# Where batches of modulation weights, gate rows and one inverse root stand in their queues: a two-layer hybrid encoder step on one core

### What does this kernel compute?

```python
def modulate(x, c, norm_g, w_mod, b_mod):
    mod = jax.nn.silu(c) @ w_mod + b_mod
    shift, scale, gate = jnp.split(mod, 3, axis=-1)
    h = rms_norm(x, norm_g) * (1 + scale[:, None, :]) + shift[:, None, :]
    return h, gate[:, None, :]
...
    for l in range(DEPTH):
        h, gate = modulate(x, c, norm_g[l], w_mod[l], b_mod[l])
        if l % 2 == 0:      # gMLP heads and RetNet heads, one output projection
            y, S, va = even_mixer(h, pos, ret_state[i], ret_blk, w_in_e[i], ...)
        else:               # gated linear attention (GLA)
            y, S = odd_mixer(h, gla_state[i], gla_blk, w_in_o[i], ...)
        x = x + gate * y
    return rms_norm(x, final_g), ...
```

### What was edited?

1. **Batches behind later granules.** A table `BEHIND` says behind which granule of SP's queue each batch stands: two granules later than before, and at the last place behind the last granule. What a batch waits for and where PE uses it stay as they were.
2. **Gate rows of the edge panels.** They get buffers of their own (`edge_g`, over buffers that are free by then) and a semaphore of their own (`edge_in`), and POOL issues them after panel 0's adds, ahead of the rows of panel 1. In GLA's last panels the load of `final_g` (1 MB) moves there too.
3. **Gate rows of RetNet's last panel 0.** POOL issues them right behind the last head's root, ahead of its first two state stores and without waiting for `yb_full`.
4. **Last GLA head.** POOL's root stands ahead of the last two state stores; DVE multiplies two of the three gate tiles (which frees `acc`) while it waits for the root, ahead of scaling `onc`.
5. **Turning y.** In GLA's last panel 0 PE transposes the last head's output after granule 1 in place of granule 0. ACT and DVE do one split more ahead of their part of it there; in RetNet's last panel 0 DVE does its part one split earlier.

```diff
+BEHIND = {n: [] for n in range(N_GM)}
+for h in range(A_HEADS):
+    for p in range(3):
+        for q in IN_HEAD[h][p]:
+            for b in range(NBATCH):
+                BEHIND[(h // 2) * (N_GM // 2) + 24 * (h % 2) + 8 * p + 2 * b + 3].append((q, b))
+for ph in range(2):
+    for i in range(8):
+        BEHIND[min(ph * (N_GM // 2) + 48 + 2 * i + 3, N_GM - 1)].append((IN_OUT[ph][i // 4], i % 4))
...
+        edge_g = {"rt": carve(7312, 2, W), "gl": carve(5140, 2, W)}
...
                 sp.dma_start(main_raw(n), src).then_inc(main_in[main_slot(n)], 16)
+                for q, b in BEHIND[n]:
+                    load_batch(q, b)
...
                 for t in range(NT):
 
                     pool.wait_ge(acc_out[t], ai + 1 + LEAD)
                     xs = x[:, t, bass.ds(pn * W, W)]
                     pool.tensor_tensor(xs, xs, out_tmp[kind][:, t, :], ALU.add).then_inc(s["x_added"], 1)
+                if kind != "gm" and before and not behind:
+                    pool.wait_ge(s["up_done"], 2 * N_RT if kind == "rt" else 2 * (N_RT + CH_GL * C_HEADS))
+                    pool.wait_ge(s["pst_out"], 16 * (B_HEADS if kind == "rt" else B_HEADS + C_HEADS))
+                    gate_rows(edge_g[kind], 3, s["edge_in"])
+                    if kind == "gl":
+                        pool.dma_start(fin_g, a["final_g"].partition_broadcast(P)).then_inc(s["fg_in"], 16)
...
                 for c in range(CH_GL):
+                    if c == CH_GL - 2 and isinstance(h, int) and h == C_HEADS - 1:
+                        rsqrt(h + (4 + A_HEADS + B_HEADS))
                     st_store(gla_piece, gla_s[0], h, c, h * CH_GL + (N_RT + c), 2)
...
                     if ends and c == CH_GL - 2:
-                        sample_norm(lambda: (update(c), update(c + 1)))
+                        def gated(t0, t1):
+                            silu(h * NT + Z_GL, lambda t: wc[t], lambda t: acc[:, t, :], t0, t1)
+
+                        sample_norm(lambda: (update(c), update(c + 1), gated(0, 2)))
+                        gated(2, 3)
+                        dve.drain()
                         for t in range(NT):
-                            silu(h * NT + Z_GL, lambda t: wc[t], lambda t: acc[:, t, :], t, t + 1)
-                            dve.drain()
                             dve.tensor_tensor(onc[:, t, :], onc[:, t, :], wc[t], ALU.mult).then_inc(s["y_done"], 1)
...
                     elif before:
-                        if g == 0:
+                        if g == 1:
                             turn_out(before, 0, True)
                             turn_out(before, 2, True)
```

More of the change, by code:

```diff
@@ L214, in build @@
             gl_const lrw_in lrw_hi lrw_done lrT_full ones_done lrT_hi lrT_done gkw_in gkw_hi gkw_done gk_full gk_ln
-            gk_done rp_done op_done dif_done exp_done dec_done lev_used kt_full kt_done fg_in final_done y_out""".split()
+            gk_done rp_done op_done dif_done exp_done dec_done lev_used kt_full kt_done edge_in fg_in final_done y_out""".split()
         s = {n: sem(n) for n in names}
@@ L584, in out, with gate_rows @@
                 layer = int(kind == "gl")
-                def gate_rows(g):
+                def gate_rows(g, pn, landed):
                     pool.dma_start(g[:, 0, :], gate_dram[layer, 0, bass.ds(pn * W, W)].partition_broadcast(P))\
-                        .then_inc(s["g_in"], 16)
+                        .then_inc(landed, 16)
                     pool.dma_start(g[:, 1, :], gate_dram[layer, 1:NC9, bass.ds(pn * W, W)]
                                    .rearrange("b (o n) -> b o n", o=1).to_broadcast([NB, LS, W]))\
-                        .then_inc(s["g_in"], 16)
+                        .then_inc(landed, 16)
+                if edge:
+                    return
                 gates = 3 if kind == "gm" and pn == 0 else 4 if layer == 0 else 8
@@ L599, in out @@
                 if not (kind == "rt" and before and not behind):
[L600 to L605, removed]
+                    gate_rows(out_g["last rt" if kind == "rt" and not behind else kind], pn, s["g_in"])
                 for t in range(NT):
@@ L675, in ret @@
                 rsqrt(h + (2 + A_HEADS))
-                for c in range(2):
-                    st_store(ret_piece, ret_s[0], h, c, h * CH_RT + c, 4)
                 if isinstance(h, int) and h == B_HEADS - 1:
[L679 to L684, removed]
                     g = out_g["last rt"]
@@ L688, in ret @@
                                    .rearrange("b (o n) -> b o n", o=1).to_broadcast([NB, LS, W])).then_inc(s["g_in"], 16)
+                for c in range(2):
+                    st_store(ret_piece, ret_s[0], h, c, h * CH_RT + c, 4)
+                if not (isinstance(h, int) and h == B_HEADS - 1):
+                    pool.wait_ge(s["o_done"], h * NT + NT + LEAD)
+                    products(ai + 2, onb, lambda t: wb[:, t, :])
                 for c in range(2, CH_RT):
@@ L894, in out @@
                     ret_state(before)
+                split(r, 1)
                 if kind != "rt" and before:
@@ L897, in out @@
                     turned(before, 2, True)
-                split(r, 1)
                 split(r, 2)
@@ L1335, in edge_tile @@
                 if t == 0:
-                    dve.wait_ge(s["g_in"], oi * 32 + 32)
+                    dve.wait_ge(s["edge_in"], 32 if kind == "rt" else 64)
                 acc_ready(dve, t, ai, r)
@@ L1339, in edge_tile @@
                 at_least(dve, s["x_added"], oi * NT + LEAD)
-                dve.tensor_tensor(tmp, acc[:, t, :], out_g[kind if kind == "gl" else "last rt"][:, t // 2, :], ALU.mult)\
+                dve.tensor_tensor(tmp, acc[:, t, :], edge_g[kind][:, t // 2, :], ALU.mult)\
                    .then_inc(acc_out[t], 1)
@@ L1391, in out @@
                         ret_update(before, 1)
+                    split(r, 1)
+                    if before:
+                        turned(before, 0, True)
                     if kind != "rt" and before:
-                        turned(before, 0, True)
                         turned(before, 2, True)
-                    split(r, 1)
                     split(r, 2)
-                    if kind == "rt" and before:
-                        turned(before, 0, True)
                     split(r, 3)
```

10 lines of the change are left out of this document (2 added, 8 removed).

### Where does the old version spend its time?

How to read it: one execution, slowest core, us unless ns; L and a number is a source line. 1 busy time by engine, 2 the same in 40 slices (tenths; PEclk the granted TensorE clock), 3 DMA queues, 4 the chain that set the end, 5 groups by cost and what they waited for, 6 DMA issues and landing times.

```text
span 2812.4 us, 36726 instructions
## 1 busy us (share of the span) xinstructions
PE 2717.4 (97%) x13329; PEld 2069.8 (74%) x13329; DVE 1276.6 (45%) x1864; ACT 890.4 (32%) x1255; POOL 523.1 (19%) x622
## 2 busy tenths in 40 slices
PE   6999999999999999999998999999999999999997
PEld 3666666776688888888877867787778877786866
DVE  2324333333345555445455454644645463544545
ACT  1412222222233232232322534333434334423421
POOL 2201021000301111311104120231212120231112
PEclk9999999999999999999999999999999999999999
DMA  9856666666655555455545254655555464655454
GB/s 378 291 204 242 220 208 203 220 225 205 209 166 176 171 172 172 154 168 169 175 124 164 85 200 144 229 160 163 175 188 178 129 214 147 204 148 194 150 187 134
DMA packets 297093, 523.44 MB, mean 186 GB/s; under 512 B 26649, under 2 KB 125097, under 8 KB 296425
## 3 DMA queue, kind: packets, MB, share of 16 engines
q1 hardware_dynamic: 256882, 389.17, 42.1%
q0 software_dynamic: 40064, 132.31, 13.8%
HBM read 460.40 MB, written 60.96 MB: 185 GB/s over the span
## 4 chain that ended last, share of the span: by engine, by line
PE 85%; DMA 5%; issue 3%; DVE 2%; POOL 2%; ACT 1%; DVEq 0%; SPq 0%; POOLq 0%; ACTq 0%
PE acc L1684 72%; PE turn L1684 5%; PE mixed L1684 4%; PE scores L1684 4%; DMA raw<-in_w_out_e 1%; DMA raw<-in_w_in_e 1%; DMA work<-gate_rows 1%; DMA state<-in_w_mod 1%; DMA work<-in_w_mod 1%; POOL work L557 1%; ACT whi L777 1%; PE turn L1832 1%; DVE state L1639 0%; POOL out L649 0%; POOL small L521 0%
## 5 line engine op out<-in xcount | busy, mean ns | idle before, releaser
L1684 PE MATMUL acc<-whi,hT_hi 128*128 128x512 f32 x2496 | 998.0, 400 | 11.7 <-DVE work L1354 4.7
L1684 PE MATMUL acc<-whi,hT_lo 128*128 128x512 f32 x2496 | 976.2, 391 | 0.0
L1684 PE MATMUL acc<-wlo,hT_hi 128*128 128x512 f32 x2496 | 975.2, 391 | 0.0
L1110 DVE TENSOR_TENSOR wlo<-raw,whi 128x1024 fp32r<-128x1024 f32 x413 | 523.0, 1275 | 605.7 <-ACT whi L763 604.7
L763 ACT ACTIVATE whi<-raw 128x1024 fp32r<-128x1024 f32 x413 | 435.6, 1058 | 932.7 <-PE acc L1684 927.9
L1684 PEld LDWEIGHTS acc<-whi,hT_hi 128*128 128x128 f32 x2496 | 470.3, 188 | 178.0 <-issue 61.8
L1684 PEld LDWEIGHTS acc<-whi,hT_lo 128*128 128x128 f32 x2496 | 470.2, 188 | 101.3
L1684 PEld LDWEIGHTS acc<-wlo,hT_hi 128*128 128x128 f32 x2496 | 471.0, 189 | 91.6
L1121 DVE TENSOR_TENSOR wlo<-raw,whi 128x1024 fp32r<-128x1024 f32 x131 | 164.2, 1255 | 379.1 <-ACT whi L777 378.3
L1684 PE MATMUL acc<-whi,yT_hi 128*128 128x512 f32 x768 | 305.7, 398 | 23.5 <-DVE work L1354 17.1
L1684 PE MATMUL acc<-wlo,yT_hi 128*128 128x512 f32 x768 | 302.4, 394 | 0.0
(11 more groups left out here) (239 smaller groups left out, 1829.4 us busy)
## 6 DMA issues: line engine op xcount, KB each, us to landing
raw<-in_w_in_o SPq DMA_DIRECT2D x384, 256.0 KB, 3.1
state<-in_w_mod SPq DMA_DIRECT2D x154, 512.0 KB, 4.8
raw<-in_w_in_e SPq DMA_DIRECT2D x256, 256.0 KB, 3.0
raw<-in_w_in_e SPq DMA_DIRECT2D x96, 512.0 KB, 6.4
out<-state POOLq DMA_DIRECT2D x96, 512.0 KB, 3.9
state<-in_state_gla POOLq DMA_DIRECT2D x64, 512.0 KB, 6.5
raw<-in_w_out_o SPq DMA_DIRECT2D x128, 256.0 KB, 3.5
raw<-in_w_out_e SPq DMA_DIRECT2D x32, 512.0 KB, 6.6
```

Source lines behind the costliest of these rows:

```text
L1110: dve.tensor_tensor(wlo[jj][:, :, :], raw[jj][:, :, :], whi[jj][:, :, :].bitcast(F32), ALU.subtract).then_inc(s["lo_ready"], 1)
L1684: return pe.matmul(out, lhsT, rhs, start=start, stop=stop, skip_group_check=True)
```

### How long did it take before?

| | before |
|---|---|
| median of 3 runs | 2813.25 us (2813.0 to 2813.5) |
| the profiled execution's own time | 2813.96 us |
| its span | 2812.4 us |
| PE busy | 2717.4 us (97%), 13329 matmuls |
| DVE busy / ACT busy / POOL busy | 1276.6 / 890.4 / 523.1 us |
| read from and written to HBM | 460.40 MB / 60.96 MB |
| mean granted TensorE clock | 0.987 |

### Faster or slower?

The edit saved 1.6% of the run time.

The changed kernel takes 2767.38 us (median of 4 runs, 2763.9 to 2770.32); the kernel before, run beside it, 2813.38 (4 runs, 2813.0 to 2813.7). The ratio is 0.9836 (95% interval 0.9819 to 0.9853). The profiled execution took 2770.32 us with a span of 2768.7, at a mean granted clock of 0.991; before it was 2813.96, 2812.4 and 0.987. The prediction of 2764 (2755 to 2777) held.

The account below looks back on a forecast made before the run. PE, 97% busy, bounds the kernel; only its idle time and the half clock after it can be won. Terms 34.4 + 6.2 + 8.6 = 49.2 us off 2813.96 give 2764.8, expected median 2764, range 2755 to 2777.

Parts of the forecast that it names:

- Part 1, 34.4 predicted: gMLP stages: batches two granules later remove 23.2 us of PE idle, 10.3 of half clock and 0.9 of slow selecting matmuls.
- I take the top: gMLP stages: of bounds from nothing to 34.4 us plus small waits, all stops were taken to go.
- signs named for part 1: gMLP stages: ACT stops waiting for raw granules, line 1354 releases PE under 2 us in all, SP's batch waits remain.
- rivals 2 and 4: gMLP batches: rival 2, double batches 2 to 3 us late, 2774, chance 0.11; rival 4, all 60 late, 2830, 0.03.
- Just in time: Double batches on SP's queue: landing in under 10.6 us against about 10.3 us available.
- RetNet's end, 6.2 predicted: RetNet's last panels: 5.2 + 1.7 - 3.1 - 1.9 + 4.3 = 6.2 us saved, range 1 to 11.
- the two terms for it, 5.2 and 1.7: RetNet's panel 1: starts 5.2 us sooner, including 1.1 from DVE's turn, and saves 1.7 us of half clock.
- delay of 2.8 us: RetNet's end: edge rows between the adds and panel 1's rows delay the latter 2.8 us, bounds 0.7 and 6.
- GLA's end, 8.6 predicted: GLA's last head, panels and edge: 5.5 - 2.0 + 5.1 = 8.6 us saved, range 4 to 12.
- a stop of 2 (0 to 6): Before GLA's panel 2: panel 1's rows, behind edge pair and final_g, land late and stop PE 2 us.
- two reasons given for the 5.5: GLA's last head: earlier root and two gate tiles multiplied meanwhile save 7.1 us, less 0.5 and 1.1, net 5.5.
- Rival 1: RetNet's and GLA's ends: extra gate rows queue up, keeping about 1 and 4 us of gain; 2774, chance 0.18.

Follow-up runs that it names:

- late store: Kernel with edge rows behind panel 1's rows and final_g behind panel 2's, plus POOL's modulation panel store moved behind gMLP panel 3's gate rows: 2756.94 us, ratio 0.9798.
- batches later: Changed kernel with every modulation batch two granules further back (+ 5 for + 3): 2767.33 us, ratio 0.9838.
- adds ahead of the wait: Late store kernel with POOL's wait for RetNet's last state stores moved from ahead of panel 0's adds to the GLA state loads: 2754.86 us, ratio 0.9789.
- two repetitions: The changed kernel run again unaltered, twice: 2764.9 us and 2767.53 us, both ratio 0.9835.

### Why was the prediction right, and where it was not?

The measured time lies in the range and the mechanism held in each part. But two terms were off by over 3 us, both in the same direction, and in RetNet's end two errors cancel.

**Part 1, 34.4 predicted, 31.2 in the profile, 29.6 alone in time.** The mechanism held: the batches go out when they did, the raw granules come two places sooner, and the stops of ACT's and DVE's splits go. Taking the upper bound was right but for one stop. The part of the step that failed is "I take the top, since DVE's splits ended within a fraction of a microsecond of each of these products": for the stop at 437.58 another releaser stood behind the split, the gate rows, which POOL could issue only after 5.34 us of waiting for its own store and which landed 3.9 us after the split. 2.10 us of idle PE stay, with 1.6 us of half clock (5.85 us for a granule that takes 4.2). The late store shows it by taking the stop away. In the three kernels without that stop (batches later, late store, adds ahead of the wait) the gMLP stages are 34.7 to 34.8 us shorter than before, close to the predicted 34.4. Two of the signs named for part 1 were thus missed: ACT still waits for raw granules, and line 1354's product (now 1363) releases PE there for 2.10 us and not for under 2.

**Batches late (rivals 2 and 4).** Neither happened, nor did two further granules bring them about. "Just in time" was close: the last pieces of the last two double batches landed at 197.63 and 207.77, and PE wanted them at 199.74 and 210.02. But that spare time hardly depends on the raw granules ahead, because PE's release of the bank sets the issue. Rival 4 was given 0.03, and even with two granules more between the places the batches are not late.

**RetNet's end, 6.2 predicted, 6.1 in the profile.** Part 3: the rows behind the stores cost 5.7 us; the two terms for it, 5.2 and 1.7, gave 6.9 with DVE's turn (1.1). The stop before panel 2 was to be 4.6 and is 4.16, 4.84 and 4.75 in the three profiled executions of the changed kernel. Of it the edge pair ahead of panel 1's accounts for about 2 us (2.22 are left without it), and the rest for POOL's wait for the landing of the stores ahead of the adds. This is what I had called the delay of 2.8 us "between the adds and panel 1's rows", plus the chain behind the adds; both readings hold. That the sum came out within 0.1 us is partly luck. Term by term, from PE's timeline: 5.1 saved up to panel 1 (predicted 5.2) and 1.6 of clock behind it (1.7), 2.7 lost at panel 2's stop (3.1) and 2.7 of clock behind that (1.9), 5.1 saved at the edge (4.3). The last two are off by 0.8 each and cancel; this gives 6.5 up to GLA's first granule, and 0.4 is lost behind it.

**GLA's end, 8.6 predicted, 5.2 in the profile.** Three terms: PE's third granule after the head starts at 2693.78, and before the change at 2738.25, 44.5 us sooner where the head's middle was 38.5 sooner. That is 5.9 for a predicted 5.5. The time from PE's last product to the end of the span fell from 16.8 to 11.5, so 5.3 for 5.1. The term that was mis-sized is "a stop of 2 (0 to 6)": the stop is 3.00 us, and with 3.0 us of half clock behind it the loss is 6.0 (63.4 us from the third granule to PE's end instead of the 57.4 without the 1 MB ahead). The two repetitions lose 5.9 and 5.5, with stops of 4.00 and 3.57. The landing came a little past the estimate, 14.6 us after the adds (2705.97 to 2720.57) where 12 to 14 were given; that the clock falls after such a stop had been counted in RetNet's end and was left out here. The 1 MB of `final_g` is the cause: without it ahead all 6.0 come back in the trace, and 4 to 6.5 us in the time.

The two reasons given for the 5.5 were not equal. The root alone is worth 1.25 us of PE's time, by one trace. The rest of it, by the trace and not by a run of its own, comes from the gate products done while DVE would have waited for the root, which free the accumulators, and from PE's turn of y behind a granule. I had not split the term, and the profile would have allowed it: before, DVE's gate products stood behind its wait for the root, and that order held them back more than the root's own place in POOL's queue.

**Order of completion.** In the changed kernel panel 1's last rows landed at 2720.57, 12.34 us after their issue and 2 us after `final_g` (issued at 2707.15, landed 2718.62); with `final_g` out of the way the same rows took 7.09 us. The Trainium skill (DMA: Bandwidth & Descriptors, Queues, rings and completion order) says that a semaphore increment lands only after every earlier write of that DMA engine. The trace agrees: the small transfer reports just behind the large one ahead of it. Transfers that simply follow one another in the queue would look the same, so these rows don't single the rule out.

**Rival 1, "gate rows queue up" (2774, 0.18)**, was the right mechanism with too high a price: only GLA's group came to its upper end, a loss of 6.0 us. The missed 5.6 us of the sum are GLA's 3.4 and part 1's 3.2, less the 1.2 of the opening, which no part of the sum had.

### What carries over to other kernels?

When a queue mixes urgent loads with loads that wait for a bank, put the urgent ones ahead as far as the bank's release still sets the waiting load's time; count in the trace how far that is instead of fearing it. A load that is moved early "to be out of the way" must also be moved behind every small load that someone waits for sooner: here 1 MB a few places too early cost 6 us and won nothing, since the last norm had it in time either way. And every PE stop of 3 us or more is to be priced with the slow matmuls after it: behind the stops before the panels 2 of 3 to 5 us they cost 1.3 to 3.0 us more.

### What did the runs show that I had not expected?

After two stops of nearly the same length at the same place, the low clock level lasted differently. The changed kernel (stop of 3.00 us) still ran at the 1.2 GHz level 5.3 us after PE resumed, while in its repetition (3.57 us, resumed at 2719.93) the granted clock was full from 4.1 us on. A matmul of PE's timeline at half speed and the stretch of the changed kernel, then the stretch of the repetition:

```profile
2726.84 0.63 PE L1695 MATMUL acc<-whi,yT_hi 128*128 128x512 f32 x1
```

```profile
2725.00:2728.00 3.00, 3.00 (x9) 2.33 (x9) 1.22 (x3) 0.00 (x0) 2.57 (x4) 0.60 0.61 186
```

```profile
2724.00:2727.00 3.00, 3.00 (x15) 2.47 (x14) 1.84 (x3) 1.06 (x1) 1.94 (x3) 1.00 0.60 202
```

PE's time from the third granule on says what that cost: 3.0 us behind the stop in the first and 1.9 in the second. In five other traces with this stop (2.94 to 4.83 us) it is 1.9 as well, so the changed kernel's profiled execution is the odd one. A half-clock term of one execution is good to a microsecond only.

The changed kernel's own executions spread over 11 us in one group (2763.66 to 2774.52), but so did the kernel before in another (2810.14 to 2821.05), so the spread is not the change's. In two profiled ones of the changed kernel, with spans of 2768.7 and 2772.9 us, nearly all of the difference has come about by the first selecting matmuls of the gMLP stages, at 170.50 and at

```profile
174.34 1.03 PE L1695 MATMUL scores<-work,sel 128*9 128x512 f32 x2
```

In that stretch most of PE's waits are for loads (10.9 us in five waits for `state<-in_w_mod`). What makes it longer in one execution than in another is left open.
